# Expert pairs of a mixture-of-experts layer: tokens gathered as rows and then transposed, expert weights re-laid in contiguous blocks, last pair peeled off

## What was changed

Three things change.

1. The gather makes rows: the selection is the stationary operand and the normalized tokens move, 4 matmuls of 512 columns instead of 16 of 128. ScalarE copies the rows to SBUF, TensorE transposes them in 8 blocks (after the transposes of the activations), and ScalarE copies again. The result has one buffer. The wait for it now stands behind the bias matmuls.
2. The expert weights are laid out ahead of the launch as `w_moe[pair, block, partition, 4096]`, so that a load of 2 MB is one contiguous block with 16 KB for each partition. Before, it was 2 pieces of 8 KB for each partition, at a pitch.
3. The last pair stands behind the loop, and the pair that ends makes no next gather. Before, `gather` ran in each pair.

```diff
         def moe_load(s, m, expert_pair):
-            w, at = (w_up, m) if m < UPL else (w_dn, m - UPL)
-            src = w[bass.ds(2 * expert_pair, 2), :, at * (SLOT // 2):(at + 1) * (SLOT // 2)]
-            sp.dma_start(ring[:, s, :].rearrange("p (e n) -> p e n", e=2),
-                         src.rearrange("e p n -> p e n")).then_inc(moe_in[s], 16)
+            src = w_moe[bass.ds(expert_pair, 1), m, :, :].rearrange("o p n -> p (o n)")
+            sp.dma_start(ring[:, s, :], src).then_inc(moe_in[s], 16)
...
 # TensorE
         def gather(pair, q):
             eng.wait_ge(sel_ready, pair * 2 + 1)
-            for c in range(KC):
-                for b in range(TB):
-                    last = eng.matmul(bank(6, 2)[:, c * P:(c + 1) * P], xn[:, b, c::KC], sel[:, q, b, :],
-                                      start=b == 0, stop=b == TB - 1)
-            last.then_inc(xg_done, 1)
+            for b in range(TB):
+                for k in range(NB):
+                    last = eng.matmul(bank(6 + k), sel[:, q, b, :], xn[:, b, k * BLKN:(k + 1) * BLKN], start=b == 0,
+                                      stop=b == TB - 1)
+            last.then_inc(xg_done, 1)
+
+        def gather_transposed(pair):
+            eng.wait_ge(rows_ready, pair + 1)
             for c in range(KC):
-                ...
+                last = eng.transpose(bank(6, 2)[:, c * P:(c + 1) * P], rows_of[:, c::KC], ident)
+            last.then_inc(xgT_done, 1)
...
+        def expert_pair(i, q, ends):
...
             eng.wait_ge(comb_added, pair * 2 + 1)
-            eng.wait_ge(xg_ready, pair + 1)
             (4 bias matmuls)
+            eng.wait_ge(xg_ready, pair + 1)
             (8 up blocks, then moe_free each)
             eng.wait_ge(comb_added, pair * 2 + 2)
-            gather(pair + 1, 1 - q)
+            if not ends:
+                gather(pair + 1, 1 - q)
             eng.wait_ge(act_ready, pair * 2 + 2)
             (transposes of selg and act)
+            if not ends:
+                gather_transposed(pair + 1)
             (2 bias matmuls, 4 down blocks)
             eng.wait_ge(y_ready, pair + 1)
-            eng.wait_ge(xg_ready, pair + 2)
+            if not ends:
+                eng.wait_ge(xg_ready, pair + 2)
             (combine)
...
-        with eng.Fori(0, n) as i:
+        with eng.Fori(0, before_end) as i:
             for q in range(2):
-                (the pair)
+                expert_pair(i, q, False)
+        for q in range(2):
+            expert_pair(before_end, q, q == 1)
...
 # ScalarE
-        def gathered(pair, q):
-            eng.wait_ge(xg_done, pair + 1)
-            eng.activation(xt_tb[:, q, :, :].rearrange("p c t -> p (c t)"), bank(6, 2), ACT.Copy).then_inc(xg_ready, 1)
+        def rows_gathered(pair):
+            eng.wait_ge(xg_done, pair + 1)
+            eng.activation(rows_of, bank(6, 2), ACT.Copy).then_inc(rows_ready, 1)
+
+        def gathered(pair):
+            eng.wait_ge(xgT_done, pair + 1)
+            eng.activation(xgT.rearrange("p c t -> p (c t)"), bank(6, 2), ACT.Copy).then_inc(xg_ready, 1)
...
 # before the launch
+    up = _np.asarray(inputs["w_gate_up"])[0].reshape(PAIRS, 2, P, UPL, SLOT // 2).transpose(0, 3, 2, 1, 4)
+    down = _np.asarray(inputs["w_down"])[0].reshape(PAIRS, 2, P, LOADS - UPL, SLOT // 2).transpose(0, 3, 2, 1, 4)
+    w_moe = _np.concatenate([up, down], axis=1).reshape(PAIRS, LOADS, P, SLOT)
```

More of the change, by code:

```diff
@@ L154, in build @@
     ysb = stage[:, 2 * D:3 * D]
+    rows_of, xgT = xt[:, 0:D], xt[:, D:2 * D].rearrange("p (c t) -> p c t", c=KC)
     glu = work[:, 0:D].rearrange("p (b n) -> p b n", b=2)
@@ L231, in gate_piece @@
         return ring[:, ORDER[q // 2], at:at + PIECE], hi[:, q % 2, :], lo[:, q % 2, :]
-    w_up = a["w_gate_up"][0].rearrange("e (p c) n -> e p (c n)", c=KC)
-    w_dn = a["w_down"][0].rearrange("e (p c) n -> e p (c n)", c=KC)
+    w_moe = a["w_moe"]
     w_pg = a["w_ple_gate"][0].rearrange("(p c) n -> p (c n)", c=KC)
@@ L269, in build @@
     sel_ready, xg_done, xg_ready = sem("sel_ready"), sem("xg_done"), sem("xg_ready")
+    rows_ready, xgT_done = sem("rows_ready"), sem("xgT_done")
     gu_half, glu_ready, sig_ready, lin_ready, mix_ready, act_ready = (
@@ L346, in _ @@
         sp.wait_ge(count_ready, 1)
-        n = sp.value_load(count[0:1, 0:1], min_val=PAIRS // 2, max_val=PASSES * PAIRS // 2)
+        before_end = sp.value_load(count[0:1, 0:1], min_val=PAIRS // 2 - 1, max_val=PASSES * PAIRS // 2 - 1)
+        n = before_end + 1
         with sp.Fori(1, n) as i:
@@ L605, in _ @@
         embedded(3)
-        gathered(0, 0)
+        rows_gathered(0)
+        gathered(0)
         eng.wait_ge(count_ready, 1)
-        n = eng.value_load(count[0:1, 0:1], min_val=PAIRS // 2, max_val=PASSES * PAIRS // 2)
-        with eng.Fori(0, n) as i:
-            for q in range(2):
[L611 to L623, removed]
+        before_end = eng.value_load(count[0:1, 0:1], min_val=PAIRS // 2 - 1, max_val=PASSES * PAIRS // 2 - 1)
@@ new lines, in _ @@
+        n = before_end + 1
+        def expert_pair(i, q, ends):
+            pair = 2 * i + q
+            for s in range(2):
+                eng.wait_ge(glu_ready, pair * 2 + (s + 1))
+                eng.activation(sigm[:, s, :], glu[:, s, :], ACT.Sigmoid, scale=ALPHA).then_inc(sig_ready, 1)
+            if not ends:
+                rows_gathered(pair + 1)
+            eng.wait_ge(sgT_done, pair + 1)
+            eng.activation(selgT.rearrange("p b t -> p (b t)"), bank(2)[:, 0:T], ACT.Copy).then_inc(sgT_ready, 1)
+            for s in range(2):
+                eng.wait_ge(aT_done, pair * 2 + (s + 1))
+                eng.activation(actT[:, 4 * s:4 * s + 4, :].rearrange("p c t -> p (c t)"), bank(s),
+                               ACT.Copy).then_inc(aT_ready, 1)
+            if not ends:
+                gathered(pair + 1)
+            eng.wait_ge(moe_free, pair * LOADS + (RING + LOADS))
+            eng.activation(ysb, bank(4, 2), ACT.Copy).then_inc(y_ready, 1)
@@ L904, in _ @@
         link(eng.tensor_reduce(passes[:, 0:1], passes[:, 1:PASSES], AX.X, ALU.add))
-        eng.tensor_scalar(count[:, :], passes[:, 0:1], PAIRS / 2, None, ALU.add).then_inc(count_ready, 1)
+        eng.tensor_scalar(count[:, :], passes[:, 0:1], PAIRS / 2 - 1, None, ALU.add).then_inc(count_ready, 1)
         eng.wait_ge(count_ready, 1)
-        n = eng.value_load(count[0:1, 0:1], min_val=PAIRS // 2, max_val=PASSES * PAIRS // 2)
-        with eng.Fori(0, n) as i:
-            for q in range(2):
[L910 to L933, removed]
@@ new lines, in _, with expert_pair @@
+        before_end = eng.value_load(count[0:1, 0:1], min_val=PAIRS // 2 - 1, max_val=PASSES * PAIRS // 2 - 1)
+        n = before_end + 1
+        def expert_pair(i, q, ends):
+            pair = 2 * i + q
+            if not ends:
+                select(pair + 1, 1 - q)
+            for s in range(2):
+                k = pair * 2 + (s + 1)
+                if s == 0:
+                    eng.wait_ge(gu_half, pair + 1)
+                else:
+                    eng.wait_ge(moe_free, pair * LOADS + (RING + UPL))
+                eng.tensor_scalar(glu[:, s, :], bank(s), LIMIT, None, ALU.min).then_inc(glu_ready, 1)
+                eng.tensor_scalar(lin[:, s, :], bank(2 + s), LIMIT, -LIMIT, ALU.min, ALU.max).then_inc(
+                    lin_ready, 1)
+                eng.wait_ge(glu_ready, k)
+                eng.wait_ge(lin_ready, k)
+                eng.scalar_tensor_tensor(out=lin[:, s, :], in0=lin[:, s, :], scalar=1.0, in1=glu[:, s, :],
+                                         op0=ALU.add, op1=ALU.mult).then_inc(mix_ready, 1)
+                eng.wait_ge(mix_ready, k)
+                eng.wait_ge(sig_ready, k)
+                eng.tensor_tensor(act[:, s * BLKN:(s + 1) * BLKN], lin[:, s, :], sigm[:, s, :],
+                                  ALU.mult).then_inc(act_ready, 1)
+            for b in (1, 0):
+                eng.wait_ge(comb_done, pair * 2 + (2 - b))
+                eng.wait_ge(comb_added, pair * 2 + (3 - b))
+                eng.tensor_tensor(h[:, b, :], h[:, b, :], bank(2 if b else 6, 2), ALU.add).then_inc(
+                    comb_added, 1)
@@ L1218, in _ @@
         gather(0, 0)
+        gather_transposed(0)
         eng.wait_ge(count_ready, 1)
-        n = eng.value_load(count[0:1, 0:1], min_val=PAIRS // 2, max_val=PASSES * PAIRS // 2)
-        with eng.Fori(0, n) as i:
-            for q in range(2):
[L1223 to L1240, removed]
-                eng.wait_ge(xg_ready, pair + 1)
-                for k in range(4):
-                    eng.matmul(bank(k), pick[:, bass.ds((i % (PAIRS // 2)) * (2 * P) + q * P, P)],
-                               bias[:, k * BLKN:(k + 1) * BLKN], start=True, stop=False, skip_group_check=True)
-                for c in range(KC):
[L1247 to L1254, removed]
-                gather(pair + 1, 1 - q)
[L1256 to L1274, removed]
-                eng.wait_ge(sgT_ready, pair + 1)
```

(74 more changed lines are left out.)

## The program it belongs to

```python
h = h + merged @ w_out[i]
h = h + _moe(_rmsnorm(h, g_moe[i]), w_router[i], b_router[i], w_gate_up[i], b_gate_up[i],
             w_down[i], b_down[i])
...
# in _moe, for each expert e and its block of tokens xe
gu = xe @ w_gate_up[e] + b_gate_up[e]            # 1024 -> 2048
glu = jnp.minimum(gu[:, :D_EXPERT], SWIGLU_LIMIT)
lin = jnp.clip(gu[:, D_EXPERT:], -SWIGLU_LIMIT, SWIGLU_LIMIT)
act = glu * jax.nn.sigmoid(SWIGLU_ALPHA * glu) * (lin + 1.0)
return act @ w_down[e] + b_down[e]               # 1024 -> 1024
...
y = yb.reshape(P, D) * slot_gate[:, None]
out = jnp.zeros((T + 1, D), yb.dtype).at[slot_tok].add(y)[:T]
```

## Baseline

| | |
|---|---|
| median of 3 runs | 1225.67 us (1225.52 to 1227.22) |
| profiled execution | 1230.71 us, span 1228.9 us |
| PE busy | 1154.7 us, 94% of the span |
| DVE, ACT busy | 24%, 18% |
| hardware DMA queue | 444.10 MB in 60112 packets, 88.1% of 16 engines' span |
| chain that ended last | PE 70%, DMA 24%, ACT 3% |
| up products, L1236 with `xt` | x2048, 448.4 us busy; 16.2 us idle before them, ended by loads of `w_gate_up` |
| down products, L1236 with `stage` | x1024, 223.3 us busy |
| gather, L1210 | x544, 134.0 us busy |
| combine, L1281 | x128, 59.1 us busy; 20.8 us idle before them, ended by the copy L623 |
| copy PSUM to `stage`, 128x1024, L623 | x16, mean 1024 ns |
| clamp, 128x512, L918 | x32, mean 688 ns |

### Its profile

The page is one execution under the profiler, slowest core; times in us unless marked ns, Lnnn a source line. Parts: engine busy times, 40 slices in busy tenths (PEclk is TensorE's granted clock), DMA queues, the critical chain, the costliest instruction groups (busy, mean ns, idle before and its releaser), DMA issues.

```text
span 1228.9 us, 12838 instructions
## 1 busy us (share of the span) xinstructions
PE 1154.7 (94%) x5328; PEld 619.7 (50%) x5328; DVE 292.5 (24%) x388; ACT 218.9 (18%) x277; POOL 30.8 (3%) x38
## 2 busy tenths in 40 slices
PE   5999998999999999999999999999999999999987
PEld 5987787745353534435353535353535353535355
DVE  4454576411111211111111111111111110212125
ACT  4554643311010101011010101010101010101033
POOL 2400000000000000000000000000000000000001
PEclk8999999999999999999999999999999999999999
DMA  9952337779999999999999999999999999999971
GB/s 306 294 215 103 120 136 283 292 293 422 422 421 422 422 422 422 422 422 422 422 422 422 422 422 422 422 422 422 422 421 422 422 422 422 422 422 422 422 299 52
DMA packets 61873, 449.40 MB, mean 366 GB/s; under 512 B 4192, under 2 KB 7932, under 8 KB 10557
## 3 DMA queue, kind: packets, MB, share of 16 engines
q1 hardware_dynamic: 60112, 444.10, 88.1%
q0 software_dynamic: 784, 2.65, 0.7%
q10 hardware_dynamic: 956, 2.36, 0.6%
HBM read 448.03 MB, written 1.07 MB: 365 GB/s over the span
## 4 chain that ended last, share of the span: by engine, by line
PE 70%; DMA 24%; ACT 3%; DVE 2%; issue 1%; SPq 0%; DVEq 0%; POOLq 0%; POOL 0%; ACTq 0%
PE ps L1236 37%; DMA ring<-in_w_gate_up 23%; PE ps L1210 11%; PE ps L974 5%; PE ps L975 5%; PE ps L976 5%; PE ps L1281 2%; ACT stage L620 1%; ACT xt L603 1%; DMA ring<-in_w_in 1%; PE ps L1046 1%; PE ps L1069 1%; ACT stage L623 1%; PE ps L1192 1%; PE ps L1243 1%
## 5 line engine op out<-in xcount | busy, mean ns | idle before, releaser
L1236 PE MATMUL ps<-ring,xt 128*64 128x512 f32 x2048 | 448.4, 595 | 16.2 <-DMA ring<-in_w_gate_up 16.2
L1236 PEld LDWEIGHTS ps<-ring,xt 128*64 128x64 f32 x2048 | 144.3, 137 | 312.9 <-issue 279.5
L1236 PE MATMUL ps<-ring,stage 128*64 128x512 f32 x1024 | 223.3, 593 | 6.9 <-ACT stage L620 6.9
L1236 PEld LDWEIGHTS ps<-ring,stage 128*64 128x64 f32 x1024 | 86.3, 137 | 137.7 <-issue 137.7
L1210 PEld LDWEIGHTS ps<-late,xn 128*128 128x128 f32 x544 | 130.8, 334 | 13.6 <-issue 13.6
L1210 PE MATMUL ps<-late,xn 128*128 128x128 f32 x544 | 134.0, 405 | 0.0
L932 DVE TENSOR_TENSOR h<-h,ps 128x1024 f32<-128x1024 f32 x32 | 39.1, 1221 | 380.4 <-PE ps L1281 380.4
L918 DVE TENSOR_SCALAR work<-ps 128x512 f32<-128x512 f32 x32 | 22.0, 688 | 422.9 <-PE ps L1236 422.9
L614 ACT ACTIVATE work<-work 128x512 f32<-128x512 f32 x32 | 20.2, 630 | 544.7 <-DVE work L918 544.7
L687 DVE TENSOR_TENSOR w_lo<-ring,w_hi 128x2048 fp32r<-128x2048 f32 x31 | 74.0, 2388 | 56.4 <-ACT w_hi L453 56.3
L974 PE MATMUL ps<-w_hi,x_hi 128*128 128x512 f32 (+1 forms) x192 | 75.3, 392 | 3.7 <-ACT x_hi L568 3.2
(11 more groups left out here) (173 smaller groups left out, 701.1 us busy)
## 6 DMA issues: line engine op xcount, KB each, us to landing
ring<-in_w_gate_up SPq DMA_DIRECT2D x128, 2048.0 KB, 28.7
ring<-in_w_down SPq DMA_DIRECT2D x64, 2048.0 KB, 27.6
ring<-in_w_in SPq DMA_DIRECT2D x10, 2048.0 KB, 8.1
ring<-in_w_out SPq DMA_DIRECT2D x2, 2048.0 KB, 7.6
ring<-in_w_ple_gate SPq DMA_DIRECT2D x2, 2048.0 KB, 33.0
ring<-in_w_in SPq DMA_DIRECT2D x3, 1024.0 KB, 11.0
ring<-in_w_gmlp_out SPq DMA_DIRECT2D x1, 2048.0 KB, 7.8
ring<-by_dist SPq DMA_DIRECT2D x1, 1536.0 KB, 13.7
```

The lines of the kernel that those rows point to most:

```text
L1236: last = eng.matmul(o[r, :], x[:, r], w[:, e, cw, n0:n0 + BLKN], start=False, stop=stop, skip_group_check=True)
```

## Forecast, written ahead of the run

The prediction took the weight loads to set the pace of the expert stage. Rate 25 us, start 4.5 us and end 4 us sum to 33.5 us less, which gives 1192 us, range 1184 to 1214.

## Measured

New time over old: 0.9845, so faster.

The kernel after takes 1209.03 us (median of 4 runs, 1206.79 to 1212.12), beside 1226.43 us for the kernel before (1225.52 to 1227.22): that is 17.4 us less by the medians. The ratio of all runs is 0.9845 (95% interval 0.9827 to 0.9863), which is about 19 us. The two profiled executions differ by more, 1228.9 against 1207.2 us of span, because the profiled one of before lay 4 us above its median.

What follows compares the result with a forecast made beforehand.

Steps and rivals of the forecast that it cites:

- the rate: Weight loads of the expert stage: rows of 16 KB raise 422 to 434 GB/s, 25 us less.
- The start: Ahead of the first pair: the gather as rows is cheaper than the old 7.7 us, so loads restart 4.5 us earlier.
- Hiding the bias matmuls under the last copy: First gather, ahead of the first up product: bias matmuls of 1.05 us hide under the last copy.
- The end: Last pair: without the useless gather the down products end with the last load, 4 us earlier.
- TensorE's time inside the stage: Expert stage: loads set the pace, so saved TensorE time gains nothing by itself; its pair falls from about 59 to 55 us.
- A collision of contiguous blocks in memory: Weight loads: engines collide, 413 GB/s, loads 20 us more, 1237 us in all; chance of a slower kernel 0.04.
- faster: Whole kernel: the outcome that it gets faster, expected at 1192 us; chance 0.94.
- same: Whole kernel: the outcome that its time counts as unchanged; chance 0.02.

Runs made afterwards that it cites:

- the filled kernel: Kernel after plus four matmuls of the row gather in the last pair, while TensorE waits for the activations; 1206.49 us, one execution.

## Afterwards

### Why the prediction was right in direction and range, and its sum nearly twice too large

Forecast were 1192 us, 33.5 us less than before, in a range of 1184 to 1214; measured were 1209.03 us, 17.4 us less by the medians.

**Where the time went.** The main cause is the longer row of the weight loads. The loads set the pace of the expert stage before and after. The 184 loads of 2 MB that follow the first 8 (those fill the ring of 8 slots ahead of the stage), 385.9 MB, run at 428.4 GB/s instead of 421.9, because a partition's 16 KB come as one row instead of two of 8 KB. With the weights' layout alone changed, the stretch from the first up product to the last up block shrank from 903.8 to 890.1 us, and the kernel ran at 0.9903 of the time before. The rest comes from the two edges of the stage: the gather and the peeled last pair alone, with the old loads, gave 0.9953 (1222.25 us).

**Row length, not contiguity, was shown to be the cause.** Contiguous blocks read in rows of 8 KB ran at 422 GB/s and took 1221.95 us. Rows of 16 KB at a pitch of 32 KB, not contiguous, ran at 428 GB/s and took 1210.68 us, like the kernel after. Rows of 4 KB gave 410 GB/s and 1251.31 us. One load of 2 MB takes 5.12, 4.97 and 4.90 us with 32, 16 and 8 rows for each of the 16 DMA engines (2.097 MB over 409.5, 421.9 and 428.4 GB/s), so each row costs an engine 9 to 9.5 ns besides its bytes. Whether the row counts on the side that is read or on the side that is written was not tested. The Trainium skill, "DMA: Bandwidth & Descriptors", section "Why small descriptors are slow (HBM only)", names a small fixed overhead for each packet. The runs agree that there is one, and show that it still counts at 8 KB; whether what costs 9 to 9.5 ns is the overhead named there, they can't tell.

**The step that failed most: the rate.** The prediction took 434 GB/s for rows of 16 KB, from a window of 10 us around the loads of the ple gate's weights (the last 4 MB, 16 KB for each partition) that read 436, and priced 25 us. The rate was 428.4. That is worth 13.9 us by the bytes (385.9 MB over 421.9 and over 428.4 GB/s: 914.7 and 900.8 us), and 13.7 us were measured. The window was too short to be a rate. The trace of the kernel before shows this by itself, in windows of the same length. The first two hold almost nothing but rows of 8 KB, the others end in the ple gate's loads. The last three values are the granted clock, the mean busy share of the DMA engines and GB/s:

```profile
1167.00:1177.00 10.00, 9.57 (x48) 7.91 (x49) 1.88 (x3) 2.83 (x5) 0.00 (x0) 1.00 1.02 423
1172.00:1182.00 10.00, 9.57 (x51) 4.97 (x52) 0.00 (x0) 2.28 (x4) 0.00 (x0) 1.00 1.04 436
...
1178.00:1188.00 10.00, 10.00 (x50) 4.08 (x48) 0.00 (x0) 0.00 (x0) 0.00 (x0) 1.00 1.01 430
1179.00:1189.00 10.00, 9.88 (x47) 3.61 (x42) 0.00 (x0) 0.08 (x1) 0.00 (x0) 1.00 0.98 418
```

Rows of 8 KB read 423 and 436, though they run at 422 over 905 us. The last two lines fell from 430 to 418 with the window moved by 1 us, in part because it then reaches to where the loads run out. The DMA share moves along: it is 1.02 and 1.04 in the first two, where the long stretch has 1.01, which suggests that a short window counts somewhat more than it should. The prediction's window had 1.03. Without the fixed time of the rows, a load would take 4.82 us, 435 GB/s (an estimate from the rates of the three row lengths). By this line 434 GB/s was out of reach with rows of 16 KB. The Trainium skill, "DMA: Bandwidth & Descriptors", section "Where 436 GB/s comes from", puts the ceiling of the 16 ports at 435; the line agrees. The same section has loads from HBM bound near 358 GB/s; this kernel, on one core, loaded at 428, and the measurement decides.

**The start: right mechanism, size off by 1.5 us.** All 8 slots of the ring are full until the first up block is used, so an earlier first up product moves the loads ahead. The gather of tokens as rows, with a copy, 8 transposes and another copy, was to make it 4.5 us earlier; measured were 3.0 (9.96 to 6.93 us from first gather to first up product). The new gather was priced as 4 instructions of 0.46 us. A float32 matmul of 128 rows and 512 columns shows as two instructions in the trace (4 matmuls in the source, x8 in the chain), so it took 3.47 us instead of 1.85. The old gather shows the same: 16 matmuls in the source, x32 in the trace of before. Hiding the bias matmuls under the last copy came true.

**A gain that nobody had priced, about 1.5 us.** The kernel before ran its first up products at a granted clock of down to 0.50 (the value behind the five engines):

```profile
256.00:258.00 2.00, 1.37 (x6) 0.60 (x8) 0.00 (x0) 1.71 (x2) 0.00 (x0) 0.88 0.02 8
258.00:260.00 2.00, 2.00 (x6) 0.47 (x4) 0.00 (x0) 0.00 (x0) 0.00 (x0) 0.50 0.00 0
260.00:262.00 2.00, 2.00 (x10) 0.65 (x8) 0.00 (x0) 0.00 (x0) 0.00 (x0) 0.77 0.00 0
```

After, it is 1.00 there, and the first slot is freed sooner. The loads that were issued from 252 to 272 us, first before and then after (how many, ns of an issue, start of the first and of the last):

```profile
L327 SPq DMA_DIRECT2D ring<-in_w_down x3: 368/368/368, 262.9 to 269.8; - x3
```

```profile
L327 SPq DMA_DIRECT2D ring<-in_w_moe x5: 328/328/328, 257.3 to 271.1; - x5
```

The first up product started at 257.68 and 253.64 us, so the first new load followed it by 5.2 us before and by 3.7 us after. The stretch up to the last up block is shorter by 1.3 to 1.8 us beyond what the rate gives, also with the old loads (903.8 to 902.0 us). Both traces with the old gather show the low clock, none of the six with the new one does. Why is open.

**The end: the useless gather did cost, but something stood behind it.** Before, TensorE gathered tokens once more after the last pair, for a pair that doesn't exist. Without this the prediction let the down products end with the last load, 4 us earlier. Measured were 2.5 us (27.4 to 24.95 us from the last up block to the end of the down products). The gather of 7.8 us had covered VectorE's chain on the last activations, which ends 7.5 us after the block lands. With it gone, TensorE stood idle for 4.0 us, and then ran at a granted clock of 0.50, its lower level of 1.2 GHz, so that transposes, bias and down products took 1.28, 0.85 and 14.72 us instead of 0.88, 0.43 and 13.9. All five profiled kernels with this idle stretch show the fall; the three in which TensorE had work there do not. With four needless matmuls in the idle stretch (one execution), the clock stayed at 1.00 and the stretch took 23.3 us, 4.1 us less than before. So VectorE's chain by itself left room for the forecast 4 us, and what took 1.6 of them away was the clock. That kernel did not keep the whole gain: its clock fell to 0.57 later, and the rest of the kernel took 0.8 us longer. The Trainium skill, "TensorE: Matmul & The Clock Gate", section "Part 1: The HAM clock gate (the "warmup" mystery)", says that activity is what releases the throttle; the trace agrees.

**What held.** TensorE's time inside the stage was worth nothing by itself: a pair without waits fell from 57.2 to 53.8 us (the prediction: 59 to 55), 52 us were gone from its busy time, and with the old loads the kernel gained only 5.8 us, which the edges of the stage account for (2.9 us in front of the first up product, 1.8 for the clock of the first pair, 1.7 behind the last up block). A collision of contiguous blocks in memory did not appear; the 413 GB/s that the prediction gave it stood on no row.

The sum as forecast was 25 + 4.5 + 4 = 33.5 us. The traces have 13.7 + 3.0 + 2.5 us for these terms, about 1.4 for the clock of the first pair and 1.0 in an unchanged stage, 21.7 in all with 0.1 behind the down products; the medians have 17.4.

The chances were too sure of themselves. The change is 1.4% by the medians and 1.55% by the ratio. If "faster" and "same" part at 2%, which is 1201 us, the result counts as the same, to which the prediction gave 0.02, though its own range went up to 1214 us.

### What to carry to other kernels

Where the loads set the pace, first ask how long the contiguous row of a partition is and how many rows a load has; TensorE time taken out of such a stage comes back only at its two edges, where the loads stand still or have ended. Read a rate from a stretch of hundreds of microseconds, and never base a gain of 2 or 3% on a window of a few transfers. Count the instructions of an operation in the trace before pricing it, and before removing work ahead of a wait, ask what it was covering.

### What the runs showed of the hardware

- Each row cost a DMA engine 9 to 9.5 ns beside its bytes: 410, 422 and 428 GB/s with rows of 4, 8 and 16 KB, in loads of 2 MB with all 16 engines busy (4 KB: one run).
- Contiguity of the block and a pitch of 32 KB made no difference that shows: 428 GB/s for both with rows of 16 KB.
- How busy TensorE was from 300 to 1100 us changed nothing in the rate: 422 GB/s with rows of 8 KB at 95% and 91%, 428 GB/s with rows of 16 KB at 97% and 92%.
- 4.0 us of idle TensorE at the end of the expert stage were followed by a granted clock of 0.50 in five of five traces; the three traces without this idle stretch kept 1.00 there. Other falls, to 0.50 in the first pair with the old gather and to 0.57 at the start of the ple gate in the filled kernel, came without such a stretch.
